# Ten input-projection tiles of a hybrid decoder step in split precision, three convolution tiles on ScalarE and GpSimd

## The chip, the cores and the metric

The kernel runs on the 8 cores of one Trainium2 chip. Each core computes 128 of the 1024 prompt positions and one of the eight sample sequences (4 tokens); no core talks to another. The metric is the device time in microseconds (us) of the slowest core. Before the change it is 294.94 us, the median of three runs (294.56 to 295.73).

## The reference

One layer with parallel branches, all in fp32, with D = 1024 features:

```python
h = _rmsnorm(x, g_mix)
z = h @ w_in + b_in      # a_lin, a_gate (1024 each) | u, v (1536 each) | g_a, g_b (1024 each)
glu = a_lin * jax.nn.sigmoid(a_gate)
ya = _depthwise_causal_conv(concat(conv_prev, glu), conv_w, conv_b)      # 31 taps
ya = jax.nn.silu(_layernorm(ya, ln_a_g, ln_a_b)) @ w_a_out
zb = jax.nn.gelu(zb); u, v = zb[:C_B], _layernorm(zb[C_B:], ln_v_g, ln_v_b)
yb = (u * _chunk_spatial_mix(v, w_s, b_s)) @ w_b_out
m = jax.nn.sigmoid(g_a) * ya + jax.nn.sigmoid(g_b) * yb
x = x + m @ w_o
x = x + jnp.square(jax.nn.relu(_rmsnorm(x, g_ffn) @ w_ff1)) @ w_ff2
x = x + jax.nn.sigmoid(_rmsnorm(x, g_ple) @ w_ple_gate + b_ple_gate) * (p @ w_ple)
```

A final RMSNorm gives y; the kernel also returns the last 30 rows of the conv input and the normalised v.

## The kernel before

**Layout and stages.** Activations lie feature-major: 128 features of one k-tile on the partitions, tokens along the free dimension, N = 132 tokens (128 prompt, 4 sample), or W = 162 where 30 tokens of history precede them. A stage makes tiles of 128 output features; a tile is a run of products, one 128x128 block of weights by 132 or 162 columns each, summed in one PSUM bank. The stages follow each other on TensorE (PE): A (16 tiles, 8 deep, 162 columns: gate and linear half of each GLU tile alternate), V (12 tiles), U (12), GATES (16), B (8 tiles, 12 deep), AO (8), PE (8 tiles, 2 deep), O (8), F1 (32), F2 (8 tiles, 32 deep), G (8). Tiles are numbered through: A is 0 to 15, V 16 to 27, U 28 to 39, GATES 40 to 55, B 56 to 63, AO 64 to 71.

**Weights.** 79 chunks of 16 blocks (1 MB each) pass through a ring of 8 slots (`weights_ring`). SyncE issues chunk c (L384) once chunk c-8 is done with, in order. Chunk 8 is V's first, chunk 28 B's first, chunk 39 O's first.

**Native and split products.** A native product (L431) multiplies fp32 by fp32; the trace has two matmul records for it. A split product needs its chunk converted in halves of 8 blocks: ScalarE writes the high half, fp32r, times 4096 (L624, `w_hi`), and VectorE the remainder in fp16 (L944, `w_lo`). PE then does one fp32r matmul of `w_hi` by high and low part of the activations side by side (L456, twice the columns) and one fp16 matmul of `w_lo` (L464). VectorE adds the two halves of the bank. B, O, F2, three quarters of F1 and half of G are split; A, V, U, GATES and AO are native. `HIGH_AFTER` and `LOW_AT` (L161 to L192) say behind which tile each chunk is converted. The four slots of `w_hi` and `w_lo` lie over buffers of the early stages (`xg`, `sig`, `lin`, `vt`, `wm` and others), so they come free late.

**Around the change.** ScalarE evacuates A's tiles as `sig` and `lin` (L645), V and U with Gelu (L649). GpSimd multiplies them to `glu` (L780). VectorE does the 31 taps of the depthwise conv, one instruction for each tap and tile (L889, L893), for tile pairs (0,1), (2,3), (4,5) ahead of v's LayerNorm and (6,7) in between its steps (`convolve`). v's mean and variance are made by PE with a matrix of ones at fixed tiles, `AUX_AT` (v_mean ahead of tile 32, v_var ahead of 36); ScalarE's squares, root and scaling of v stand behind tiles 32, 35 and 38 (L1124). Until B only four PSUM banks serve as accumulators; the other two hold the conv's partial sums.

**From AO to O.** ScalarE converts O's chunks 39, 40, 41 behind the first AO tiles. VectorE makes each m tile from an AO tile (L997, L1000, cast to fp16 at L937), and from the third on does one low half within each (`low_parts`). ScalarE copies the high part of m (L706), GpSimd makes the low part (L799), and O's first tile needs all eight m tiles: its first seven products run ahead, the eighth waits for the last m tile.

```python
for k in range(KD):    # DVE, stage AO (shortened)
    done(j); m = bank(j) * gate_a      # L997
    next(parts)                        # one low half of an O chunk
    m += gated; m_16 = f16(m)          # L1000, L937
```

## Time and profile before

| Profiled execution | |
|---|---|
| its time; span of its slowest core (core 2); spans of all cores | 296.42 us; 294.7 us; 292.7 to 294.7 us |
| PE busy | 284.9 us (97%) |
| VectorE (DVE) busy | 249.4 us (85%) |
| ScalarE (ACT) busy | 164.9 us (56%) |
| GpSimd (POOL) busy | 56.6 us (19%) |
| HBM read, mean rate | 85.13 MB, 296 GB/s in all |
| granted clock, all cores | 0.993 to 0.999 |

Times are us from the span's start unless a row says ns. The busy time of an engine is the union of its instructions; a matmul's end is modelled, so the pace of PE is read from start to start. In brackets at a row's end stands the idle time of the engine before that row, and what ended it. "SPq" is SyncE's queue, which only issues DMAs. The table's 1.7 us between span and time lie around the execution.

### The profile page before, as it was taken

What the parts mean: (1) busy time and instruction counts of PE and PEld (TensorE: products, weight loads), DVE (VectorE), ACT (ScalarE), POOL (GpSimd) and SP (SyncE); (2) the same over time, 40 slices, a digit from 0 to 9 for tenths busy, and PEclk for the clock granted to TensorE, in tenths of its full rate; (3) what the DMA queues carried; (4) which work ended last, traced back from release to release, by engine and by line L of the source; (5) the groups of instructions that cost most, each with busy time, mean ns of one, the idle gap of its engine ahead of it and who ended that gap; (6) DMA issues with size and microseconds to landing.
All of it is one profiled execution on the core that took longest, in us unless ns stands there. A gap on an engine that the chain in (4) does not pass through costs nothing.

```text
span 294.7 us, 6598 instructions; the slowest of 8 cores (292.7 to 294.7 us)
## 1 busy us (share of the span) xinstructions
PE 284.9 (97%) x2634; PEld 279.4 (95%) x2634; DVE 249.4 (85%) x567; ACT 164.9 (56%) x302; POOL 56.6 (19%) x92
## 2 busy tenths in 40 slices
PE   8899999999999999999999999999999999999992
PEld 8799999999999999999999999999999999999991
DVE  1459999999999856959479689999999999994784
ACT  3322113222358535949063796785859688876383
POOL 1021222100000022000027470353325110021000
PEclk9999999999999999999999999999999999999997
DMA  7999999999999999999999999999999999995001
GB/s 165 311 329 331 350 329 343 334 258 323 341 320 338 374 272 295 324 318 319 325 348 323 299 325 323 321 313 315 331 340 329 340 343 325 351 336 194 0 3 73
DMA packets 13711, 87.16 MB, mean 296 GB/s; under 512 B 1648, under 2 KB 2416, under 8 KB 3824
## 3 DMA queue, kind: packets, MB, share of 16 engines
q1 hardware_dynamic: 12240, 83.70, 86.6%
q10 hardware_dynamic: 1440, 3.04, 3.7%
q8 instruction: 21, 0.34, 0.5%
q14 instruction: 10, 0.08, 0.1%
HBM read 85.13 MB, written 1.60 MB: 294 GB/s over the span
## 4 chain that ended last, share of the span: by engine, by line
DVE 51%; PE 23%; DMA 10%; ACT 6%; issue 6%; POOL 1%; SPq 0%; ACTq 0%; DVEq 0%; POOLq 0%
DVE acc L893 18%; DVE w_lo L944 18%; PE acc L456 10%; DMA weights_ring<-weights_in 7%; PE acc L431 7%; PE acc L464 5%; DMA x<-x_in 3%; DVE halves L1051 3%; ACT w_hi L624 2%; DVE relu L1056 2%; ACT vn L672 2%; DVE sq L832 1%; DVE f L937 1%; DVE vsq L832 1%; PE aux L511 1%
## 5 line engine op out<-in xcount | busy, mean ns | idle before, releaser
L944 DVE SCALAR_TENSOR_TENSOR w_lo<-weights_ring,w_hi 128x1024 f16<-128x1024 f32 x80 | 98.4, 1271 | 2.9 <-ACT w_hi L624 2.9
L431 PE MATMUL acc<-h,weights_ring 128*128 128x132 f32 (+1 forms) x832 | 100.3, 280 | 0.0
L431 PEld LDWEIGHTS acc<-h,weights_ring 128*128 128x128 f32 x832 | 99.4, 189 | 0.0
L624 ACT ACTIVATE w_hi<-weights_ring 128x1024 fp32r<-128x1024 f32 x80 | 79.7, 1047 | 12.9 <-PE acc L464 7.5
L893 DVE SCALAR_TENSOR_TENSOR acc<-glu,taps,acc 128x128 f32<-128x128 f32 x232 | 60.6, 348 | 0.0
L456 PE MATMUL acc<-f_hl,w_hi 128*128 128x264 f32 x256 | 35.4, 290 | 0.2 <-DVE f L937 0.2
L456 PE MATMUL acc<-xg_hl,w_hi 128*128 128x264 f32 x224 | 33.9, 293 | 0.4 <-DVE relu L1056 0.4
L456 PEld LDWEIGHTS acc<-f_hl,w_hi 128*128 128x128 f32 x256 | 32.2, 189 | 0.4 <-POOL f_hl L799 0.4
L456 PEld LDWEIGHTS acc<-xg_hl,w_hi 128*128 128x128 f32 x224 | 28.8, 189 | 0.6 <-DVE relu L1056 0.6
L799 POOL TENSOR_TENSOR f_hl<-f,f_hl 128x264 fp32r<-128x264 f32 x16 | 19.1, 1195 | 34.1 <-ACT f L732 34.1
L431 PE MATMUL acc<-gate_b,weights_ring 128*128 128x132 f32 x160 | 19.3, 278 | 0.1
L431 PEld LDWEIGHTS acc<-gate_b,weights_ring 128*128 128x128 f32 x160 | 18.5, 190 | 0.3 <-ACT gate_b L717 0.3
L799 POOL TENSOR_TENSOR xg_hl<-gate_b,xg_hl 128x132 fp32r<-128x132 f32 x16 | 10.0, 623 | 42.3 <-ACT xg_hl L739 39.5
L464 PE MATMUL acc<-xg,w_lo 128*128 128x132 f16 x224 | 18.0, 222 | 0.0
L464 PE MATMUL acc<-f,w_lo 128*128 128x132 f16 x256 | 17.9, 221 | 0.0
L464 PEld LDWEIGHTS acc<-f,w_lo 128*128 128x128 f16 x256 | 15.0, 97 | 0.8
L799 POOL TENSOR_TENSOR m_hl<-m,m_hl 128x132 fp32r<-128x132 f32 x8 | 7.8, 976 | 40.6 <-ACT m_hl L706 40.5
L431 PE MATMUL acc<-conv,weights_ring 128*128 128x132 f32 x128 | 14.6, 276 | 0.0
L431 PEld LDWEIGHTS acc<-conv,weights_ring 128*128 128x128 f32 x128 | 14.5, 190 | 0.0
L731 ACT ACTIVATE f_hl<-relu 128x264 fp32r<-128x264 f32 x16 | 6.7, 418 | 13.6 <-DVE relu L1056 13.6
L464 PEld LDWEIGHTS acc<-xg,w_lo 128*128 128x128 f16 x224 | 13.0, 97 | 1.3
L456 PE MATMUL acc<-gb_hl,w_hi 128*128 128x264 f32 x96 | 13.7, 291 | 0.0
(132 smaller groups left out, 335.1 us busy)
## 6 DMA issues: line engine op xcount, KB each, us to landing
weights_ring<-weights_in SPq DMA_DIRECT2D x77, 1024.0 KB, 16.1
weights_ring<-first_tiles_in SPq DMA_DIRECT2D x4, 512.0 KB, 9.8
v_out<-vn ACTq DMA_DIRECT2D x1, 792.0 KB, 10.3
wm<-ws_t_in ACTq DMA_DIRECT2D x1, 512.0 KB, 9.7
bs_p<-bs_p_in ACTq DMA_DIRECT2D x1, 512.0 KB, 19.1
x<-x_in SPq DMA_DIRECT2D x1, 324.0 KB, 3.8
x<-x_in ACTq DMA_DIRECT2D x1, 324.0 KB, 8.7
y_out<-m SPq DMA_DIRECT2D x1, 264.0 KB, 2.1
```

Source lines behind the costliest of these rows:

```text
L431: last = pe.matmul(bank(j, n), w, operand(k), start=k == 0, stop=k == depth - 1)
L456: pe.matmul(bank(j, 2 * N), w_hi[q % SPLIT_SLOTS][:, n * P:(n + 1) * P], hl(k), start=k == 0, stop=False)
L464: return pe.matmul(bank(j), w_lo[q % SPLIT_SLOTS][:, n * P:(n + 1) * P], low(k), start=False, stop=stop)
L624: act.activation(high, raw, ACT.Copy, scale=UP).then_inc(w_hi_done, 1)
L672: act.activation(vn[:, k, :], vt[:, k, :], ACT.Identity, scale=col(LNV_G, k), bias=col(LNV_B, k)).then_inc(vn_done, 1)
L731: act.activation(f_hl[:, 2 * p:2 * p + 2, 0, :], two_rows(relu, p), ACT.Square)
L799: pool.tensor_tensor(hl[:, :, 1, :], rows, hl[:, :, 0, :].bitcast(F32), ALU.subtract).then_inc(done, 1)
L832: dve.tensor_tensor(out, a, b, ALU.add).then_inc(folded, 1)
L893: dve.scalar_tensor_tensor(out=dst, in0=src, scalar=w, in1=sums[:, i, :], op0=ALU.mult, op1=ALU.add).then_inc(conv_step, 1)
L944: dve.scalar_tensor_tensor(out=lower, in0=raw, scalar=UP, in1=high.bitcast(F32), op0=ALU.mult, op1=ALU.subtract).then_inc(w_lo_done, 1)
L1051: dve.tensor_reduce(source, banks.rearrange("p b (s t) -> p b t s", s=2), AX_X, ALU.add).then_inc(summed, 1)
L1056: dve.scalar_tensor_tensor(out=two_rows(relu, p), in0=source, scalar=0.0, in1=over_tiles(inverse_rms, 2), op0=ALU.max, op1=ALU.mult).then_ ...
```

## The change

Five chunks of A (3 to 7, tiles 6 to 15) are split products with 162 columns. Their `w_hi` and `w_lo` use split slots 2 and 3 in turn; ScalarE makes the high halves behind tiles 3, 5, 6, 8 and 10, VectorE the low halves in its own order. h itself is split: high part by ScalarE (`h_hl`), low part by GpSimd between its first and second GLU tile, fp16 copy by VectorE (`h_16`). VectorE adds the two halves of each bank into one of four rows (`a_rows`), from which ScalarE evacuates. These chunks' ring slots are released by the low half, not by the tile.

Conv tiles 2, 6 and 7 leave VectorE: ScalarE multiplies each tap (`prod`, 93 instructions of 128x128, spread 3 behind each of A's tiles 11 to 15, 5 behind each of V's first ten tiles, 4 behind each of U's until they are done); GpSimd adds eight taps at a time and then folds. Tile 7's adds wait until the sum for v's variance is done. VectorE does the other five tiles in a new order. v_mean and v_var go to tiles 31 and 35, the squares, root and scaling behind 31, 34 and 37. `taps` moves into the buffer of `pt`, whose load moves behind GATES, and evacuating GATES waits until GpSimd's sums are done.

VectorE, from the last scaling of an accumulator to the start of the conv. Before (`acc<-glu,taps` are conv steps):

```order
L863 TENSOR_TENSOR acc<-acc,rstd 128x162 [waits tile_done]
L879 COPY glu<-xa 128x8x30 [waits hist_loaded,taps_loaded]
L889 TENSOR_SCALAR acc<-glu,taps 128x128 [waits glu_done,hist_placed]
L889 TENSOR_SCALAR acc<-glu,taps 128x128 [waits glu_done]
L893 SCALAR_TENSOR_TENSOR acc<-glu,taps,acc 128x128 [waits conv_step] x58
L893 SCALAR_TENSOR_TENSOR conv<-glu,taps,acc 128x128 [waits conv_step] x2
L889 TENSOR_SCALAR acc<-glu,taps 128x128 [waits glu_done] x2
```

After, where `h_78` is the fp16 copy, `w_lo` rows are low halves of A's chunks, `a_rows` rows add a bank's halves:

```order
L995 TENSOR_TENSOR acc<-acc,rstd 128x162 [waits tile_done]
L1007 TENSOR_SCALAR h_78<-h 128x1296 [waits h_done]
L1013 COPY glu<-xa 128x8x30 [waits hist_loaded,taps_loaded]
L1027 TENSOR_SCALAR acc<-glu,pt 128x128 [waits glu_done,taps_loaded,hist_placed]
L1027 TENSOR_SCALAR acc<-glu,pt 128x128 [waits glu_done]
L1031 SCALAR_TENSOR_TENSOR acc<-glu,pt,acc 128x128 [waits conv_step] x4
L1039 SCALAR_TENSOR_TENSOR w_lo_96<-weights_ring,w_hi_97 128x1024 [waits w_hi_done] x2
L1031 SCALAR_TENSOR_TENSOR acc<-glu,pt,acc 128x128 [waits conv_step] x8
L1039 SCALAR_TENSOR_TENSOR w_lo_98<-weights_ring,w_hi_99 128x1024 [waits w_hi_done]
L1049 TENSOR_REDUCE a_rows<-acc 128x162 [waits tile_done]
L1039 SCALAR_TENSOR_TENSOR w_lo_98<-weights_ring,w_hi_99 128x1024 [waits w_hi_done]
L1049 TENSOR_REDUCE a_rows<-acc 128x162 [waits tile_done]
```

The first 6 conv steps are followed by the first chunk's two low halves, and after 8 more steps low halves and bank sums alternate up to A's end.

ScalarE, at the start of V. Before:

```order
L645 ACTIVATE lin<-acc,cols 128x162 [waits tile_done]
L649 ACT_TABLE_LOAD
L649 ACTIVATE vt<-acc,cols 128x132 [waits tile_done]
L654 DMA wm<-ws_t_in 128x1024
L655 DMA ws<-ws_s_in 128x192
L656 DMA bs_p<-bs_p_in 128x1024
L657 DMA bs_s<-bs_s_in 128x48
L658 DMA pt<-p_in 128x264
L649 ACTIVATE vt<-acc,cols 128x132 [waits tile_done] x11
L661 DMA window_out<-pe_out 128x480 [waits window_copied]
```

After (`prod` rows are single taps of the conv):

```order
L724 ACTIVATE lin<-a_rows,cols 128x162 [waits early_summed]
L707 ACTIVATE prod<-glu,pt 128x128 x3
L743 ACT_TABLE_LOAD
L743 ACTIVATE vt<-acc,cols 128x132 [waits tile_done]
L748 DMA wm<-ws_t_in 128x1024
L749 DMA ws<-ws_s_in 128x192
L750 DMA bs_p<-bs_p_in 128x1024
L751 DMA bs_s<-bs_s_in 128x48
L707 ACTIVATE prod<-glu,pt 128x128 x5
L743 ACTIVATE vt<-acc,cols 128x132 [waits tile_done]
L707 ACTIVATE prod<-glu,pt 128x128 x5
```

Between every two evacuations of V now stand five products, and the load of `pt` is gone from this place.

GpSimd, behind the last GLU tile. Before:

```order
L786 COPY pe_out<-glu 128x240 [waits glu_done]
L788 COPY pe_out<-glu 128x240 [waits hist_placed]
L791 AFFINE_SELECT wm<-wm 128x1024 [waits wm_loaded]
L796 MEMSET ws 128x12x3 [waits ws_loaded]
L796 MEMSET ws 128x12x2
L796 MEMSET ws 128x12
L799 TENSOR_TENSOR gb_hl<-gb,gb_hl 128x3x132 [waits gb_hi_done] x4
```

After:

```order
L911 COPY pe_out<-glu 128x240 [waits glu_done]
L913 COPY pe_out<-glu 128x240 [waits hist_placed]
L887 TENSOR_TENSOR prod<-prod 128x1024 [waits products_made]
L887 TENSOR_TENSOR prod<-prod 128x1024 [waits side_added,products_made]
L887 TENSOR_TENSOR prod<-prod 128x896 [waits side_added,products_made]
L890 TENSOR_TENSOR prod<-prod 128x512 [waits side_added]
L892 TENSOR_TENSOR prod<-prod 128x256 [waits side_added]
L894 TENSOR_TENSOR conv<-prod 128x128 [waits side_added]
L923 AFFINE_SELECT wm<-wm 128x1024 [waits wm_loaded]
L928 MEMSET ws 128x12x3 [waits ws_loaded]
...
L887 TENSOR_TENSOR prod<-prod 128x1024 [waits products_made,total_done]
```

Six adds of one conv tile stand ahead of the masking of `wm`, six of the next behind it (left out), and the third tile's first add, the last row, waits for a sum of VectorE (`total_done`).

The diff, cut to its core:

```diff
+EARLY_SPLIT = (3, 4, 5, 6, 7)
+EARLY_SLOTS = (2, 3)
...
-AUX_AT = {"v_mean": 32, "v_var": 36, "turn0": 42, "turn1": 42, "turn2": 43,
+AUX_AT = {"v_mean": 31, "v_var": 35, "turn0": 42, "turn1": 42, "turn2": 43,
...
-    return stage in SPLIT_STAGES
+    return stage in SPLIT_STAGES or c in EARLY_SPLIT
...
+EARLY_HIGH_AT = (3, 5, 6, 8, 10)
...
+SIDE_TILES = (2, 6, 7)
+DVE_TILES = tuple(k for k in range(KD) if k not in SIDE_TILES)
+TAP_GROUP, PROD_ROWS = 8, 5
...
+            pe.wait_ge(h_lo_done, KD // X_PIECE)
+            pe.wait_ge(h_16_done, 1)
+            for i in EARLY_TILES:
+                split_product("A", i, lambda k: h_hl[:, k].rearrange("p s t -> p (s t)"), lambda k: h_16[:, k, :], None, W)
...
+                        earlier = SIDE_GROUPS * n + group - PROD_ROWS
+                        if at == 0 and earlier >= 0:
+                            tile, row = divmod(earlier, SIDE_GROUPS)
+                            act.wait_ge(side_added, SIDE_SUMS * tile + (row or SIDE_SUMS))
...
+                            made = act.activation(dst, src, ACT.Copy, scale=w)
...
+                    if j in EARLY_TILES:
+                        act.wait_ge(early_summed, EARLY_TILES.index(j) + 1)
+                        act.activation(dst[:, i, :], early_row(j), func, bias=col(bias, i), scale=DOWN).then_inc(made, 1)
...
+                    high_parts(HIGH_AFTER.get(j, []))
+                    if j > EARLY_HIGH_AT[-1]:
+                        side_products(3)
...
-                    act.dma_start(pt[:, :, :], io["p"]).then_inc(p_loaded, 16)
...
+                if i < KB - 2:
+                    side_products(5)
...
+                side_products(4)
+            act.wait_ge(side_added, SIDE_SUMS * len(SIDE_TILES))
...
+            act.dma_start(pt[:, :, :], io["p"]).then_inc(p_loaded, 16)
...
+                pool.tensor_tensor(sums[:, 0:count, :], sums[:, 0:count, :], row[:, 0:count, :], ALU.add).then_inc(side_added, 1)
...
+            for n in range(len(SIDE_TILES)):
+                if n == 2:
+                    pool.wait_ge(total_done, 3)
+                for group in range(1, SIDE_GROUPS):
+                    add_products(n, group)
...
+            taps_of((0, 1), 3)
+            low_half(0, 0)
+            low_half(0, 1)
+            taps_of((0, 1), 4)
+            for q in range(1, N_EARLY):
+                for part in range(2):
+                    low_half(q, part)
+                    early_sum(EARLY_TILES[2 * q - 2 + part])
+            taps_of((0, 1), 3)
+            early_sum(EARLY_TILES[-2])
+            taps_of((0, 1), 3)
+            early_sum(EARLY_TILES[-1])
+            taps_of((0, 1), TAPS - 13)
+            taps_of((3, 4, 5), 10)
...
-V_SQUARE_AT, V_ROOT_AT, VN_AT, TURN_AT = 32, 35, 38, 41
+V_SQUARE_AT, V_ROOT_AT, VN_AT, TURN_AT = 31, 34, 37, 41
```

## Rows read from the trace of the kernel before

**Rows 1.** core 2 by stretches: us, busy us by engine, PEclk, DMA share, GB/s

```profile
18.00:48.00 30.00, 30.00 (x223) 30.00 (x222) 27.89 (x106) 6.79 (x15) 7.17 (x22) 1.00 1.00 339
...
100.00:126.00 26.00, 26.00 (x226) 25.79 (x225) 18.78 (x33) 14.47 (x26) 4.12 (x4) 1.00 1.00 314
126.00:149.00 23.00, 23.00 (x240) 22.54 (x240) 14.48 (x30) 10.53 (x18) 0.47 (x1) 1.00 1.00 321
```

**Rows 2.** PE in order of time: start, us, operation, count [idle before <-releaser]

```profile
13.05 6.78 PE L431 MATMUL acc<-xg,weights_ring 128*128 128x162 f32 x48
19.67 0.58 PE L431 MATMUL acc<-h,weights_ring 128*128 128x162 f32 x3
...
83.10 0.49 PE L489 MATMUL aux<-total,ones_b 128*128 128x132 f32 x2 [0.42 <-DVE total L845]
...
161.12 1.10 PE L456 MATMUL acc<-m_hl,w_hi 128*128 128x264 f32 x7
...
162.87 0.39 PE L456 MATMUL acc<-m_hl,w_hi 128*128 128x264 f32 x1 [0.22 <-POOL m_hl L799]
...
209.73 1.21 PE L456 MATMUL acc<-xg_hl,w_hi 128*128 128x264 f32 x8
...
211.23 1.21 PE L456 MATMUL acc<-xg_hl,w_hi 128*128 128x264 f32 x8
```

**Rows 3.** the chain that ended last, 127 to 162 us: start, us, what

```profile
127.75 21.10 DMA weights_ring<-weights_in
...
148.93 1.07 ACT w_hi L624
...
160.31 1.13 DVE w_lo L944
```

**Rows 4.** ScalarE of core 2, the first conversion for O

```profile
148.93 2.01 ACT L624 ACTIVATE w_hi<-weights_ring 128x1024 fp32r<-128x1024 f32 x2 [2.76 <-DMA weights_ring<-weights_in]
```

**Rows 5.** ScalarE of core 0, the same conversion

```profile
145.22 1.99 ACT L624 ACTIVATE w_hi<-weights_ring 128x1024 fp32r<-128x1024 f32 x2
```

**Rows 6.** SyncE's waits: line, waited for: us in total, times, longest

```profile
SPq L384 <- PE acc L431: 157.1, 37, 10.2
```

**Rows 7.** groups by line: xcount | busy us, mean ns | idle before

```profile
L944 DVE SCALAR_TENSOR_TENSOR w_lo<-weights_ring,w_hi 128x1024 f16<-128x1024 f32 x80 | 98.4, 1271 | 2.9 <-ACT w_hi L624 2.9
L624 ACT ACTIVATE w_hi<-weights_ring 128x1024 fp32r<-128x1024 f32 x80 | 79.7, 1047 | 12.9 <-PE acc L464 7.5 <-DMA weights_ring<-weights_in 5.0
...
L1051 DVE TENSOR_REDUCE halves<-acc 128x264 f32<-128x528 f32 x12 | 8.3, 696 | 0.0
...
L978 DVE TENSOR_REDUCE halves<-acc 128x132 f32<-128x264 f32 x8 | 3.4, 429 | 4.5 <-PE acc L464 4.5
```

**Rows 8.** VectorE in order of time: conv steps, v first sum

```profile
26.82 10.42 DVE L893 SCALAR_TENSOR_TENSOR acc<-glu,taps,acc 128x128 f32<-128x128 f32 x40
...
72.68 0.98 DVE L832 TENSOR_TENSOR vsq<-vt 128x792 f32<-128x792 f32 x1
...
74.63 0.30 DVE L845 TENSOR_TENSOR total<-vsq 128x132 f32<-128x132 f32 x1
```

**Rows 9.** ScalarE in order of time: v's last tile, scaled copies

```profile
67.95 0.37 ACT L649 ACTIVATE vt<-acc,cols 128x132 f32<-128x132 f32 x1 [1.43 <-PE acc L431]
...
173.56 0.39 ACT L718 ACTIVATE xg_hl<-u,cols 128x132 fp32r<-128x132 f32 x1
173.85 0.39 ACT L717 ACTIVATE gate_b<-u,cols 128x132 f32<-128x132 f32 x1
```

**Rows 10.** GpSimd in order of time, alone and beside VectorE

```profile
106.20 1.03 POOL L799 TENSOR_TENSOR gb_hl<-gb,gb_hl 128x396 fp32r<-128x396 f32 x1 [43.82 <-ACT gb_hl L682]
...
160.27 1.51 POOL L799 TENSOR_TENSOR m_hl<-m,m_hl 128x132 fp32r<-128x132 f32 x1 [0.57 <-ACT m_hl L706]
162.35 0.46 POOL L799 TENSOR_TENSOR m_hl<-m,m_hl 128x132 fp32r<-128x132 f32 x1 [0.57 <-ACT m_hl L706]
```

More of the change, by code:

```diff
@@ L191 @@
         HIGH_AFTER.setdefault(_high, []).append(_q)
-    for _part in range(2):
+    for _part in range(len(_low)):
         LOW_AT.setdefault(_low[_part], []).append((_q, _part))
@@ L239, in build @@
             w_hi.append(sb(f"w_hi{slot}", [CHUNK_W * P], F32R))
-        early_slots = 2
         assert place["next"] >= end
@@ L896, in _, with convolve @@
-            for pair in range(3):
-                convolve(pair, 0, TAPS)
+            steps, last_step = {"n": 0}, {}
+            def convolve(k, count):
+                row = sums[:, DVE_TILES.index(k), :]
+                for _ in range(count):
+                    step, tap = last_step.get(k, (0, -1))
+                    tap += 1
+                    src, w = glu[:, k, tap:tap + CHUNK], taps[:, k, tap:tap + 1]
+                    if tap == 0:
+                        dve.wait_ge(glu_done, 2 * (k + 1))
+                        dve.tensor_scalar(row, src, w, taps[:, k, TAPS:TAPS + 1], ALU.mult, ALU.add).then_inc(conv_step, 1)
+                    else:
+                        dve.wait_ge(conv_step, step)
+                        dst = conv[:, k, 0:CHUNK] if tap == TAPS - 1 else row
+                        dve.scalar_tensor_tensor(out=dst, in0=src, scalar=w, in1=row, op0=ALU.mult, op1=ALU.add).then_inc(conv_step, 1)
+                    steps["n"] += 1
+                    last_step[k] = steps["n"], tap
@@ new lines, in low_half, with early_sum @@
+            def low_half(q, part):
+                high, lower, raw = split_part(q, part)
+                dve.wait_ge(w_hi_done, 2 * q + part + 1)
+                dve.scalar_tensor_tensor(out=lower, in0=raw, scalar=UP, in1=high.bitcast(F32),
+                                         op0=ALU.mult, op1=ALU.subtract).then_inc(w_lo_done, 1)
+            def early_sum(j):
+                n = EARLY_TILES.index(j)
+                if n >= 4:
+                    back = EARLY_TILES[n - 4]
+                    dve.wait_ge((sig_done, lin_done)[back % 2], back // 2 + 1)
+                done(j)
+                dve.tensor_reduce(early_row(j), bank(j, 2 * W).rearrange("p (s t) -> p t s", s=2), AX_X, ALU.add).then_inc(early_summed, 1)
@@ new lines, in taps_of @@
+            def taps_of(tiles, count):
+                for _ in range(count):
+                    for k in tiles:
+                        convolve(k, 1)
+            dve.wait_ge(taps_loaded, 16)
+            taps_of((0, 1), 3)
[6 more added lines that the diff above has]
+                    early_sum(EARLY_TILES[2 * q - 2 + part])
@@ L941, in low_parts @@
                 for q, part in LOW_AT.get(j, []):
[L942 to L945 removed]
+                    low_half(q, part)
                     yield
```

187 lines of the change are left out of this document (125 added, 62 removed).

## The prediction

> **What bounds the kernel now.** I read the stretches first, then PE in order of time, then the chain of waits and the few places where an engine waits for DMA, and last the groups, for prices. The stretches [rows 1] show two resources full at once: PE is busy in 30.00 of 30.00 us, 26.00 of 26.00 and 23.00 of 23.00, at a granted clock of 1.00 (the upper level, 2.4 GHz), and the DMA share is 1.00 in the same three. PE in order of time [rows 2] has hardly a gap: 0.42 us ahead of v_var at 83.10, and 0.22 us ahead of the record at 162.87, the eighth product of O's first tile, which waits for the last tile of m. So time taken off PE in A comes forward as far as O's first tile at once; what happens there is the question.
>
> The chain [rows 3] answers it. Weights issued at 127.75 are under way for 21.10 us, to 148.85; ScalarE's first conversion for O starts at 148.93 and VectorE is on the chain with O's low halves until the last starts at 160.31. ScalarE had been idle for 2.76 us before that conversion, and the weights ended it [rows 4]. From landing to O's eighth product 162.87 - 148.85 = 14.0 us go by, and VectorE fills them: six tiles of m, one low half in each. So O is reached twice at nearly the same moment: by PE at 161.12 [rows 2], and by stream, ScalarE and VectorE. On core 0 the conversion starts at 145.22 and waits for nothing [rows 5]; that core has room there, core 2, the slowest, has none.
>
> **The change, part by part.** The working is against the profiled execution, 296.42 us: core 2's span of 294.7 us and 1.7 around it. It lies 1.5 above the median, 294.94; I carry the difference over.
>
> *PE in A.* Three native tiles of 162 columns take 19.67 - 13.05 = 6.62 us, 2.21 each; a split tile of the same depth with 132 columns takes 211.23 - 209.73 = 1.50 [rows 2]. No row shows a split with 162. If its time grows with the columns it is 1.50 x 162/132 = 1.84, and ten tiles give back 10 x (2.21 - 1.84) = 3.7 us. The ends: 7.1 if the 1.50 stayed, 0 if it cost what native does. I take 3.7, scaled from the nearest row, since the native row is of another type.
>
> *Feeding the split tiles.* A chunk is two tiles, 3.7 us of PE. VectorE needs for it two low halves at 1.27 and two bank sums; a sum over 528 takes 696 ns and one over 264 takes 429 [rows 7], so over 324 about 0.49. That is 3.5 us, 0.2 less than PE takes. ScalarE needs two high halves at 1.05 and two evacuations at some 0.4 (0.37 for 132 columns [rows 9]), 2.9 us. The steady part fits. The first chunk has no lead: high half, then low half, must pass before tile 6 can end, and 14 conv steps stand around its low halves. I charge 1.0 us (0 to 2.3, one high and one low half in full). A gains 2.7 us.
>
> *GpSimd in A.* Its four low parts of h, 324 wide, stand ahead of the second GLU tile. From 1.03 us for 396 columns and 0.46 for 132 [rows 10], 2.16 ns a column, they cost 0.9 each, 3.5 together, beside PE's tiles 4 and 5 (4.4 us). They cost nothing, or up to 1 us if VectorE gets in their way.
>
> *VectorE before v's mean.* A conv step costs 10.42/40 = 0.26 us [rows 8]. Ahead of v's first sum stand 92 steps instead of 186: -24.5. Added: ten low halves (12.7), ten bank sums (4.9), the fp16 copy of h (no row; at most 1). Net 5.9 to 6.9 less, so VectorE reaches that sum at about 66.3 instead of 72.68 and could end it at 68.6 instead of 74.93 [rows 8]. PE, 2.7 us earlier and asking one tile (1.8) sooner, wants it 4.5 us earlier, at about 70.5. This fits if v's last tile is there: ScalarE made it at 67.95 + 0.37 [rows 9].
>
> *ScalarE in V.* A scaled copy comes every 0.29 to 0.30 us [rows 9]; five and one evacuation make 1.85, against 1.80 of PE a tile. Over ten tiles it falls 0.5 behind. With four banks PE feels that only when it is four tiles (7.2 us) behind, so I cost it at nothing. If that cover is used up, by a wait for GpSimd's adds, v's last tile comes late; queued behind a waiting product are V's evacuations, and PE and VectorE wait for those (a rival below).
>
> *GpSimd's adds.* By 2.16 ns a column the adds of 1024, 1024, 896, 512, 256 and 128 cost 2.4, 2.4, 2.1, 1.3, 0.7 and 0.5: 9.4 us a conv tile, 28 in all. GpSimd stood idle for 43.82 us before 106.20 [rows 10], so this is hidden; the third tile's adds stand behind v's variance.
>
> *The rest.* Aux tiles: 31 and 35 follow the earlier VectorE. pt's load moves behind GATES; it is wanted only at stage PE, just ahead of O: 0.
>
> *Sum up to O:* PE arrives 2.7 us earlier (limits: 3 later to 7.1 earlier), at 158.4 on core 2.
>
> *At O.* Its eighth product still waits for landing + 14.0 us. The edit takes nothing out of those 14: the same six low halves and casts. So the gain is only what chunk 39 lands earlier. Ends: 0, if the stream was full anyway (DMA share 1.00, at 314 and 321 GB/s [rows 1]); and 3.1 us, if earlier slots lift both stretches to the 339 GB/s of 18 to 48 us: 26 x 25 + 23 x 18 = 1064 KB, over 339. The share of 1.00 is the nearer row; I take 0.7. PE then stands idle for 2.7 - 0.7 = 2.0 us ahead of O's eighth product. Cores with room, like core 0, gain the full 2.7, but the slowest sets the time.
>
> Profiled: 296.42 - 0.7 = 295.7; for the median 294.94 - 0.7 = 294.2.
>
> **The rivals.** *The stream follows.* SyncE waited 157.1 us for PE in 37 waits [rows 6]: each slot is refilled when PE lets go of it, so an earlier PE issues earlier. If the 314 GB/s come from that, chunk 39 lands up to 3.1 us earlier, PE's 2.7 decide, and the time is 292.2. For it: the lower rates. Against it: a share of 1.00 leaves an earlier issue nothing to use. The Trainium skill (HBM Reference, Specifications) gives each of two streaming cores about 358 GB/s. By that page there is room above 314 and this rival would be right; the row at 339 is the most that a stretch here shows.
>
> *v's sums behind GpSimd's adds.* One low part of m takes GpSimd 0.46 us alone and 1.51 beside VectorE's low half [rows 10]: one holds the other up. If an add of 2.4 us is running as v's first sum starts, VectorE loses up to 2.4 there and 1.3, 0.7 and 0.5 at its next three instructions, 4.9 in all. With ScalarE's product held for GpSimd, some 2 us more, v's sum ends near 68.6 + 6.9 = 75.5, PE leaves v_mean 5.0 late, and reaches O 5.0 - 2.7 = 2.3 us later than before: 297.2. It decides as soon as the sum is over 4.6 us late (1.9 of slack, then 2.7). Against it: conv steps read their partial sums from PSUM and need not collide; the third tile waits. The Trainium skill (SBUF — State Buffer, Who interferes with whom) says that a VectorE instruction with two SBUF inputs and a GpSimd instruction that reads SBUF exclude each other for a whole instruction. By that rule, with which the 1.51 agrees, the 4.9 is what an unlucky meeting costs; conv steps stay out of it.
>
> *The clock falls at O.* If PE's new wait drops the clock to the lower of its two levels, 1.2 GHz, a tile of 1.50 us takes 3.0 until it is back. No row shows how long that lasts; for two tiles it is 3 us, an estimate: 294.2 + 3.0 = 297.2. Against it: the wait is 2 us, broken by seven products, and the granted clock stands at 1.00 in every stretch read [rows 1]. The Trainium skill (TensorE: Matmul & The Clock Gate, HAM oscillation) says that a long enough wait does this; no run here shows it yet.
>
> *Nothing gained in A.* If a 162-column split costs what native does, PE arrives no earlier: 294.9, the same verdict as the forecast.
>
> **How the numbers follow.** Forecast (held at O; the last rival is in it) 0.52, stream follows 0.26, v's sums 0.17, clock 0.05. This kernel's runs spread so that 0.5%, 1.5 us, is about what can be told from no change: faster is under 293.5, slower over 296.4. Faster: 0.9 of the second case and 0.2 of the first, 0.34. Slower: 0.75 of the third and fourth and 0.05 of the first, 0.19. Same: 0.47. The likeliest case alone spans 293.0 to 295.4 (gain at O 1.9 to -0.5). The range goes on to 291.9, the second case, and to 296.9, most of the third.
>
> **What would show it.** Right: tiles 6 to 15 at 1.84 us from start to start and V begun 2 to 3 us earlier; ScalarE's first conversion for O ended by weights again, within 1 us of 148.9, after a longer idle time; PE idle 1.5 to 3 us ahead of O's eighth product; F1 and F2 begun within 1 us of before. Wrong: chunk 39 landed 2 us or more earlier and O moved with it; or PE idle at v_mean or v_var by more than 1.5 us; or a granted clock under 1.00 in O.

## The result, and the profile after

The changed kernel takes 296.97 us (median of 4 runs, 296.74 to 297.67), the kernel before 294.96 (294.56 to 295.73): a ratio of 1.0069, interval 1.0043 to 1.0096, so 2.0 us slower. The forecast was 294.2 with a range up to 296.9, and a change of at most 0.5% as likeliest. Both missed: the time lies just outside the range, and it moved the other way. The profiled execution took 297.05 us; its slowest core is core 7, with a span of 295.3 us. In the experiments e1 to e8 and e13 to e18 below all cores, those of the kernel before too (322 to 336 us), stood at a granted clock of 0.82 to 0.92 and PE never waited at v's sum, so only durations on VectorE and GpSimd are used from them; in five of e9's six runs two cores stood at about 0.90 (317.0 to 318.0 us), and only the other six cores are used.

PE in order of time, core 7 of the changed kernel (start, us, operation, count, idle time before it and its releaser), answers to [rows 2]:

```profile
24.40 1.45 PE L503 MATMUL acc<-h_hl,w_hi 128*128 128x324 f32 x8
...
26.35 1.42 PE L503 MATMUL acc<-h_hl,w_hi 128*128 128x324 f32 x8
...
28.15 1.42 PE L503 MATMUL acc<-h_hl,w_hi 128*128 128x324 f32 x8
30.14 0.75 PE L511 MATMUL acc<-h,w_lo 128*128 128x162 f16 x8 [0.57 <-DVE w_lo L1039]
...
43.38 27.36 PE L478 MATMUL acc<-h,weights_ring 128*128 128x132 f32 x240
74.02 0.81 PE L536 MATMUL aux<-total,ones_b 128*128 128x132 f32 x2 [3.28 <-DVE total L977]
74.62 8.64 PE L478 MATMUL acc<-h,weights_ring 128*128 128x132 f32 x64
83.10 0.39 PE L536 MATMUL aux<-total,ones_b 128*128 128x132 f32 x2
...
99.15 0.66 PE L549 MATMUL aux<-ident,vn 128*128 128x128 f32 x4 [0.38 <-ACT v_tok L774]
```

The split tiles start 28.15 - 26.35 = 1.80 us apart, against 2.21 for the native ones in [rows 2], and PE waits once, 0.57 us in tile 8, for the first low half of the second chunk; the first chunk's own low half cost some 0.14 us in tile 6 (25.80 - 24.40 = 1.40 from its high to its low products, against 27.61 - 26.35 = 1.26 in tile 7, rows of the same view). V begins at 43.38, 30.3 us after the product for the first norm (13.10); before, that was 12.67 to 46.15 (13.05 + 15 x 2.207), 33.5 us. So A gave back 3.2 us. Then PE stands idle for 3.28 us ahead of v's mean (74.02), and v's variance follows 9.1 us later (83.10), where before it was 8.1 (74.98 to 83.10 [rows 2]), some of it idle, with the same four tiles between.

VectorE of the changed kernel, core 7, and GpSimd beside it (same columns):

```profile
55.78 7.06 DVE L1031 SCALAR_TENSOR_TENSOR acc<-glu,pt,acc 128x128 f32<-128x128 f32 x27
62.75 6.95 DVE L1074 TENSOR_TENSOR sq<-glu,pt 128x248 f32<-128x248 f32 x4
...
73.67 0.29 DVE L977 TENSOR_TENSOR total<-vsq 128x132 f32<-128x132 f32 x1
...
81.89 4.74 DVE L1031 SCALAR_TENSOR_TENSOR acc<-glu,pt,acc 128x128 f32<-128x128 f32 x18
...
87.55 3.25 DVE L1089 TENSOR_TENSOR vt<-vt,rstd 128x1584 f32<-128x1584 f32 x1
```

```profile
62.01 2.36 POOL L887 TENSOR_TENSOR prod<-prod 128x1024 f32<-128x1024 f32 x1 [1.71 <-ACT prod L707]
64.60 4.82 POOL L887 TENSOR_TENSOR prod<-prod 128x1024 f32<-128x1024 f32 x2 [0.23 <-ACT prod L707]
...
82.05 7.08 POOL L887 TENSOR_TENSOR prod<-prod 128x1024 f32<-128x1024 f32 x3 [9.17 <-DVE total L977]
```

VectorE in the kernel before, core 2, the same three places; it answers to [rows 8]:

```profile
69.92 1.39 DVE L900 TENSOR_TENSOR sq<-glu,taps 128x248 f32<-128x248 f32 x4
...
82.96 3.71 DVE L893 SCALAR_TENSOR_TENSOR acc<-glu,taps,acc 128x128 f32<-128x128 f32 x14
...
87.58 1.81 DVE L916 TENSOR_TENSOR vt<-vt,rstd 128x1584 f32<-128x1584 f32 x1
```

The conv steps kept their price beside GpSimd's adds: the 18 from 81.89 on, beside the first two long adds of tile 7, took 4.74 us, 0.26 each, like the 27 ahead of the samples. The samples' part of the conv did not: its four products (`sq<-glu`) read two SBUF tiles, and beside the three long adds of conv tile 6 they took 6.95 us instead of 1.39. They begin at 62.75, in the first of the three, and end at 69.70, just behind the third (64.60 + 4.82). Scaling v (`vt<-vt,rstd`), which meets the adds of tile 7, took 3.25 instead of 1.81. This is the Trainium skill's rule (SBUF — State Buffer, Who interferes with whom) that was weighed in the prediction, an exclusive lock for a whole instruction, and the trace agrees with it. What the prediction got wrong is which instructions would meet. On all eight cores the first add of tile 6 begins 0.74 to 0.76 us ahead of the products, and they take 6.92 to 6.96.

By stretches, core 7 of the changed kernel (us, busy us by engine, PEclk, DMA share, GB/s), beside [rows 1]:

```profile
18.00:48.00 30.00, 29.43 (x250) 28.11 (x249) 29.18 (x62) 21.40 (x42) 16.39 (x27) 1.00 1.00 340
70.00:74.00 4.00, 0.74 (x7) 0.54 (x5) 3.86 (x7) 1.63 (x6) 2.73 (x3) 0.98 1.05 351
74.00:77.50 3.50, 3.48 (x17) 3.48 (x18) 3.50 (x10) 1.32 (x5) 0.00 (x0) 0.54 0.94 302
77.50:82.00 4.50, 4.50 (x43) 4.50 (x42) 4.25 (x12) 4.10 (x11) 0.00 (x0) 1.00 0.98 330
100.00:126.00 26.00, 26.00 (x226) 25.80 (x225) 17.92 (x35) 14.43 (x26) 4.11 (x4) 1.00 0.91 292
126.00:149.00 23.00, 23.00 (x240) 22.54 (x239) 15.44 (x28) 12.05 (x21) 0.46 (x1) 1.00 0.94 308
```

In the 3.5 us behind PE's idle time the granted clock is 0.54, near the lower of the two levels (1.2 GHz), then 1.00 again. The kernel before stands at 1.00 there. That long idle time brings the clock down is what the Trainium skill (TensorE: Matmul & The Clock Gate, HAM oscillation) says, and here six of the eight cores show it (0.50 to 0.63 over 3.5 us). Cores 4 and 6 kept 1.00 behind the same 3.28 to 3.29 us: the wait alone does not settle it. DMA is no longer full in the last two stretches, 0.91 and 0.94 against 1.00 in [rows 1].

The chain of waits of the changed kernel, core 7 (start, us, what):

```profile
62.84 6.88 DVE sq L1074 x4
...
81.97 4.66 DVE acc L1031 x18
...
87.55 3.26 DVE vt L1089
...
90.83 4.77 ACT vn L768 x12
...
99.15 0.66 PE aux L549 x4
```

The same of the kernel before, core 2, ahead of [rows 3]:

```profile
54.52 14.98 DVE acc L893 x58
...
83.04 3.62 DVE acc L893 x14
...
87.58 1.82 DVE vt L916
89.42 4.77 ACT vn L672 x12
...
97.47 0.66 PE aux L502 x4
```

Before 62.84 the changed kernel's chain is nearly all VectorE, back to 28.96; then come the samples' products, v's sum, PE's product with it, v's variance, scaling, ScalarE's `vn` and the third transposes. So it was in the kernel before: from 21.84 to 97.47 its chain, too, runs through the conv and v's LayerNorm. The prediction read that chain from 127 us on only. What is gone is its part at O: in the changed kernel the chain goes from PE straight into VectorE's low halves at 150.5, and no DMA of weights stands in it there.

One interval sums it up: from PE's product for v's mean to the third transposes of v (`ident,vn`) the kernel before takes 22.49 us on each of its 8 cores, the changed one 25.0 (25.0 to 25.1 on seven cores, 25.8 on core 5). That it does not vary from core to core says that a chain sets it and not PE; cores 4 and 6, which kept their clock, have the same 25.0. Core 5, whose clock stayed low longest (0.50, then 0.70 over the next 3.5 us), is the one where PE came later than the chain. By the medians of the cores v's mean comes 1.1 us earlier than before (73.22 for 74.30), the third transposes 1.45 later (98.24 for 96.79). From there to the start of the last product it is 190.3 for 190.7, so at the last product some 0.8 us of the 1.45 are left (288.25 for 287.5).

### The profile page after: what moved, and what is told of

Read it like the earlier page. It is cut to its first block, busy times and chain, and to the rows that moved or that the text cites. A ratio compares the mean times of both kernels' runs of the same rounds, so it can differ in the third digit from the quotient of the medians.

```text
span 295.3 us, 6681 instructions; the slowest of 8 cores (293.7 to 295.3 us)
## 1 busy us (share of the span) xinstructions
PE 281.4 (95%) x2634; PEld 274.9 (93%) x2634; DVE 251.1 (85%) x495; ACT 201.4 (68%) x409; POOL 96.4 (33%) x114
## 4 chain that ended last, share of the span: by engine, by line
DVE 45%; PE 34%; issue 6%; ACT 6%; DMA 3%; POOL 3%; ACTq 0%; DVEq 0%; POOLq 0%
DVE w_lo L1039 18%; PE acc L503 14%; PE acc L478 12%; DVE acc L1031 9%; PE acc L511 7%; DMA x<-x_in 3%; DVE halves L1222 3%; DVE sq L1074 2%; DVE relu L1227 2%; ACT vn L768 2%; ACT w_hi L674 2%; DVE f L1111 1%; DVE a_rows L1049 1%; DVE vsq L964 1%; PE aux L558 1%
## 5 line engine op out<-in xcount | busy, mean ns | idle before, releaser
L1039 DVE SCALAR_TENSOR_TENSOR w_lo<-weights_ring,w_hi 128x1024 f16<-128x1024 f32 x90 | 110.8, 1269 | 1.4 <-ACT w_hi L674 1.4
L674 ACT ACTIVATE w_hi<-weights_ring 128x1024 fp32r<-128x1024 f32 x90 | 89.6, 1047 | 9.6 <-PE acc L511 7.5
L478 PE MATMUL acc<-h,weights_ring 128*128 128x132 f32 (+1 forms) x672 | 79.9, 279 | 0.0
L478 PEld LDWEIGHTS acc<-h,weights_ring 128*128 128x128 f32 x672 | 78.8, 192 | 0.1
L1031 DVE SCALAR_TENSOR_TENSOR acc<-glu,pt,acc 128x128 f32<-128x128 f32 x145 | 38.3, 347 | 0.0
L707 ACT ACTIVATE prod<-glu,pt 128x128 f32<-128x128 f32 x90 | 29.0, 397 | 4.6 <-POOL conv L894 4.6
L887 POOL TENSOR_TENSOR prod<-prod 128x1024 f32<-128x1024 f32 (+1 forms) x9 | 20.7, 2295 | 12.9 <-DVE total L977 9.2
L931 POOL TENSOR_TENSOR m_hl<-m,m_hl 128x132 fp32r<-128x132 f32 x8 | 8.9, 1107 | 38.6 <-ACT m_hl L808 38.6
L899 POOL TENSOR_TENSOR glu<-lin,sig 128x158 f32<-128x158 f32 x8 | 5.8, 721 | 28.5 <-ACT lin L730 17.1
```

Source lines behind the costliest of these rows:

```text
L478: last = pe.matmul(bank(j, n), w, operand(k), start=k == 0, stop=k == depth - 1)
L674: act.activation(high, raw, ACT.Copy, scale=UP).then_inc(w_hi_done, 1)
L707: made = act.activation(dst, src, ACT.Copy, scale=w)
L887: pool.tensor_tensor(sums[:, 0:count, :], sums[:, 0:count, :], row[:, 0:count, :], ALU.add).then_inc(side_added, 1)
L931: pool.tensor_tensor(hl[:, :, 1, :], rows, hl[:, :, 0, :].bitcast(F32), ALU.subtract).then_inc(done, 1)
L1031: dve.scalar_tensor_tensor(out=dst, in0=src, scalar=w, in1=row, op0=ALU.mult, op1=ALU.add).then_inc(conv_step, 1)
```

## The experiments

**Is it GpSimd?** Two kernels: the samples' conv moved behind v's sum (`e1_samples_late`), and tile 6's adds made one column wide (`e3_small_adds`, which so leaves out most of that tile's sums). The second diff shows the grouped adds; two folds are narrowed alike.

```diff
             taps_of((3, 4, 5), 10)
-            (samples: four products, reduce, bias)
+            taps_of((3, 4, 5), 3)
             dve.wait_ge(v_done, KB)
             sum_tiles(vt, N, KB, vsq)
-            taps_of((3, 4, 5), 3)
+            (samples: four products, reduce, bias)
             wait_aux(dve, "v_mean")
```

```diff
-  pool.tensor_tensor(sums[:, 0:count, :], sums[:, 0:count, :], row[:, 0:count, :], ALU.add)
+  w = 1 if n == 1 else CHUNK
+  pool.tensor_tensor(sums[:, 0:count, 0:w], sums[:, 0:count, 0:w], row[:, 0:count, 0:w], ALU.add)
...
```

> The changed kernel with VectorE's work on the samples' conv (four products, a sum, a bias) moved behind v's first sum, and nine conv steps moved ahead in its place. Theory (the port): GpSimd's adds stretched those four products from 1.39 to 6.93 us, PE waited 3.3 us at tile 31 for v's sum, and the clock granted behind that wait was 0.50 and then 0.77, some 2.6 us more. Then v's sum ends at about 70.1 us (bound by V's last evacuation), PE waits under 0.7 us there, the granted clock stays at 1.00, and PE reaches O 5 to 5.5 us earlier. If O is then held by its weights, as forecast, the time is 294 to 295.5; if it is not held, about 291.5. Rival (VectorE simply has too much ahead of the sum, with or without GpSimd): the sum stays at about 72 us or later, and the time at 296 to 297.

> The changed kernel with GpSimd's adds for conv tile 6 made one column wide in each row, so this kernel leaves out most of that tile's sums; number and order of instructions stay. Theory (the port): the samples' four products take 1.4 to 1.8 us instead of 6.9, v's first sum ends at 70 to 70.5, PE waits under 0.7 us, the clock stays at 1.00, the time is as with the samples moved, 291.5 to 295.5. Rival (too much work ahead of the sum, or slow products for another reason): the products keep 5 us or more, the time 296 to 297.

They took 329.25 and 328.89 us (before 334.85). The four products on core 0, first with the samples moved, then in the old place with the small adds, and third in the old place with the adds whole (`e2_fill`, below, measured beside them):

```profile
72.53 1.39 DVE L1077 TENSOR_TENSOR sq<-glu,pt 128x248 f32<-128x248 f32 x4
```

```profile
61.85 1.39 DVE L1075 TENSOR_TENSOR sq<-glu,pt 128x248 f32<-128x248 f32 x4
```

```profile
61.58 6.94 DVE L1077 TENSOR_TENSOR sq<-glu,pt 128x248 f32<-128x248 f32 x4
```

In the old place with nothing but the adds made short, 6.94 us are 1.39 again. So the adds cost the 5.5 us; that VectorE had too much to do is ruled out for these instructions.

Which of the two pays depends on who begins. In `e2_fill` the first add begins ahead of the products on cores 0 and 1 (60.84 against 61.58 on core 0), and they take 6.94 and 7.15 us. On its other six cores the products begin first (62.30 on core 2, its first add at 62.45) and take 1.38 to 1.40; there the three adds wait instead, and take 8.17 us together on core 2, where tile 7's three take 7.08. The same holds for the scaling of v: in `e3_small_adds` it begins at 86.57 on core 0, tile 7's third add at 86.73, and it takes 1.81, the add 3.60 (2.08 for the same add of tile 6 in `e1_samples_late`). In the changed kernel the products lose by those 0.74 us.

**What is the late sum worth?** The kernel with the samples moved, again: `e5_samples_late_again` (329.84 us, before 335.66), with nothing to wait for on PE, and `e9_samples_late_third`.

> The kernel with the samples' conv moved behind v's first sum, once more: in its first run the whole chip stood at a granted clock of 0.81 to 0.89, the kernel before too (334.85 us), and PE was so slow that nothing waited. Of the theory that run showed the four products at 1.39 us in the new place, where GpSimd had stopped, against 6.9 in the old. On an undisturbed chip as expected before: PE waits under 0.7 us at tile 31, the clock behind it stays at 1.00, 294 to 295.5 us if O is held by its weights, about 291.5 if it is not; 296 to 297 by the rival.

> The kernel with the samples' conv behind v's first sum, a third time, on a chip that stands at the upper clock: both runs so far fell on chips at a granted clock of 0.81 to 0.91. Expected as before: PE waits under 0.7 us at tile 31, clock 1.00 behind it, PE at O 5 to 5.5 us earlier than in the changed kernel; 294 to 295.5 us if O is held by its weights, about 291.5 if it is not; 296 to 297 by the rival (too much work on VectorE in any case).

Of `e9_samples_late_third` one time is left, 296.37 us with the kernel before at 294.89, which is too little for a verdict. VectorE of core 2 in the kernel before (the sum's middle steps), then VectorE, PE and one stretch (columns as above) of core 2 of this kernel, with a granted clock of 0.991 over its span:

```profile
73.69 0.90 DVE L832 TENSOR_TENSOR vsq<-vsq 128x396 f32<-128x396 f32 x2
```

```profile
67.20 1.49 DVE L964 TENSOR_TENSOR vsq<-vt 128x792 f32<-128x792 f32 x1 [3.42 <-ACT vt L743]
68.72 2.25 DVE L964 TENSOR_TENSOR vsq<-vsq 128x396 f32<-128x396 f32 x2
71.01 0.49 DVE L977 TENSOR_TENSOR total<-vsq 128x132 f32<-128x132 f32 x1
```

```profile
71.56 0.49 PE L536 MATMUL aux<-total,ones_b 128*128 128x132 f32 x2 [2.20 <-DVE total L977]
...
97.00 0.66 PE L549 MATMUL aux<-ident,vn 128*128 128x128 f32 x4 [0.58 <-ACT v_tok L774]
```

```profile
71.60:75.00 3.40, 3.40 (x21) 3.40 (x22) 3.33 (x7) 2.48 (x9) 0.00 (x0) 0.69 0.98 298
```

The samples are out of the way, and now the sums themselves meet the adds: 0.98, 0.90 and 0.30 us in the kernel before (the first and the last in [rows 8]) became 1.49, 2.25 and 0.49. That is the prediction's rival as it was told, with 2.05 of its 4.9 us. PE still waits for 2.20 us (2.20 to 2.25 on all six cores), and the third transposes come 25.4 us behind v's mean. Behind that wait the clock falls to 0.69 on this core and to 0.53 on core 6; the other four of the six keep 1.00. The expected 0.7 us of waiting was wrong.

**Does the low clock cost the time?** The changed kernel with ten products of constants ahead of the wait (`e2_fill`, `e6_fill_again` and `e12_fill_third` are the same kernel).

```diff
+                    if name == "v_mean":
+                        for _ in range(10):
+                            pe.matmul(aux[:, 1, 0:P], ones_d[:, :], ones_b[:, :], start=True, stop=True)
                     pe.wait_ge(total_done, order.index(name) + 1)
```

> The changed kernel with ten extra products of constants on PE, into the bank that v's mean is about to use, between tile 30 and the wait for v's sum: the wait stays, PE is busy in most of it. Theory (the wait, then the clock): v's sum still ends at 72 to 73.5 us, so the 3.3 us are still lost, but the clock granted behind it stays near 1.00 and 2 to 2.6 us come back: 294.4 to 295. Rival (the low clock behind the wait comes from something else, or costs little): still 0.5 to 0.8 there, time within 0.5 us of 297.

> The kernel with ten products of constants in front of the wait for v's sum, once more, on an undisturbed chip. Theory (the wait, then the clock): the sum still late, the clock behind it near 1.00, 294.4 to 295 us. Rival: 0.5 to 0.8 again, within 0.5 us of 297.

> The changed kernel with ten products of constants in front of the wait for v's sum, on a chip that stands at the upper clock. Theory (a long wait drops the clock): v's sum as late as in the changed kernel, the clock behind it near 1.00, 2 to 2.6 us come back: 294.4 to 295. Rival (low clock for another reason): 0.5 to 0.8 behind it again, and within 0.5 us of 297.

In `e2_fill` and `e6_fill_again` (330.7 and 332.13 us) PE came to the sum after it was made, so neither expectation was put to the test. `e12_fill_third` took 296.32 us, ratio to before 1.0037 (1.0023 to 1.0050). Core 6, its slowest:

```profile
70.32 2.39 PE L543 MATMUL aux<-ones_b,ones_d 128*128 128x128 f32 x20
73.78 0.49 PE L536 MATMUL aux<-total,ones_b 128*128 128x132 f32 x2 [1.06 <-DVE total L980]
...
98.79 0.66 PE L552 MATMUL aux<-ident,vn 128*128 128x128 f32 x4 [0.62 <-ACT v_tok L777]
```

```profile
73.80:77.30 3.50, 3.50 (x31) 3.50 (x32) 3.50 (x10) 1.65 (x6) 0.00 (x0) 1.00 0.98 309
```

The sum is as late as in the changed kernel, 1.06 us of idle time are left, and the clock stays at 1.00, on all eight cores, where the changed kernel lost it on six. So without the idle time of 3.3 us it does not fall. But the price was wrong: 2 to 2.6 us were expected back, and the two intervals allow -0.2 to 2.2 (1.0043 - 1.0050 and 1.0096 - 1.0023, of 295), 0.65 by the medians, 0.9 by the ratios. The third transposes still come 25.0 us behind v's mean, on all cores: while the chain of v runs on VectorE and ScalarE, a faster PE only waits for it later (0.62 us there). On most cores this wait hides the loss of clock: a run's median core spans 294.0 us here and 294.2 in the changed kernel. On the cores that lose most it does not, and the slowest core sets the time: it spans 294.6 here, 295.2 there.

**Does the chain alone hold it?** The samples moved and v's products back at tiles 32 and 36, with the split (`e10_late_32`) and with A native (`e11_late_32_native`).

```diff
-AUX_AT = {"v_mean": 31, "v_var": 35, ...
+AUX_AT = {"v_mean": 32, "v_var": 36, ...
-V_SQUARE_AT, V_ROOT_AT, VN_AT, TURN_AT = 31, 34, 37, 41
+V_SQUARE_AT, V_ROOT_AT, VN_AT, TURN_AT = 32, 35, 38, 41
...
-EARLY_SPLIT = (3, 4, 5, 6, 7)        # e11 only
+EARLY_SPLIT = ()
```

> The kernel with the samples' conv behind v's first sum, and v's products back at tiles 32 and 36 (ScalarE's steps one tile later). With the samples moved alone, the sum still met GpSimd's adds (0.98, 0.90 and 0.30 us became 1.49, 2.25 and 0.49) and PE waited 2.37 us at tile 31, with a granted clock of 0.69 behind it. One tile later PE asks 1.8 us later. Expected by all theories: a wait under 0.7 us, clock 1.00 behind it, PE at O about 4 us earlier than with the samples moved alone, near 157 us. Theory held at O (the forecast): chunk 39 still lands at 144 to 148 us, O's eighth product waits for landing + 14, PE stands idle 2 us or more there on the slowest core, and the time is 293.5 to 295. Rival, the stream follows PE: chunk 39 lands 2 to 3 us earlier, no idle time at O, 291 to 292.5.

> As the kernel with the samples moved and tiles 32 and 36, but A's ten split tiles native again; three conv tiles on ScalarE and GpSimd are all that is left of the change. PE is at V some 4 us later. Held at O: within 1 us of the kernel with the split. Stream follows PE: 3 to 4 us slower than it. By both some 294 to 295.5 us itself.

(The wait of 2.37 us in the first expectation is 2.20 to 2.25 in the trace.) Measured together, with the kernel before at 295.25: 297.09 us (ratio 1.0056, 1.0039 to 1.0073) and 299.02 (1.0126, 1.0108 to 1.0143). The slowest core of each, PE in order of time, core 4 with the split, then core 7 native; and core 4 by stretches:

```profile
72.57 0.49 PE L536 MATMUL aux<-total,ones_b 128*128 128x132 f32 x2 [0.43 <-DVE total L977]
...
97.74 0.66 PE L549 MATMUL aux<-ident,vn 128*128 128x128 f32 x4 [2.26 <-ACT v_tok L774]
```

```profile
72.50:80.00 7.50, 7.43 (x66) 7.43 (x66) 7.36 (x16) 6.98 (x21) 0.00 (x0) 1.00 1.01 313
94.00:97.70 3.70, 1.48 (x14) 1.29 (x12) 3.67 (x15) 3.24 (x8) 0.00 (x0) 1.00 1.00 321
98.00:101.50 3.50, 3.50 (x21) 3.50 (x19) 1.72 (x6) 1.03 (x3) 0.00 (x0) 0.57 0.94 382
```

```profile
74.64 0.49 PE L536 MATMUL aux<-total,ones_b 128*128 128x132 f32 x2
...
99.83 0.90 PE L549 MATMUL aux<-ident,vn 128*128 128x128 f32 x4 [2.26 <-ACT v_tok L774]
```

PE now passes v's mean with 0.43 us of idle time at a clock of 1.00, by the medians of the cores 2.5 us earlier than before (71.78 for 74.30). It does not help: the third transposes come 25.2 us later, at the same time as before (96.96 for 96.79). There PE waits 2.26 us for ScalarE's `v_tok`, the clock falls to 0.57, and this time nothing hides it: from there to the last product it takes 192.0 us by the median of the cores, where the changed kernel takes 190.3 and the one before 190.7. The cores themselves show the price: behind 2.25 to 2.26 us of waiting the clock fell on seven of the eight here, which then take 191.9 to 192.3 us; core 5 kept 1.00 and takes 190.0. In `e11_late_32_native` four fell (191.9 to 192.3) and four did not (190.2 to 190.4). So the lost clock costs 1.5 to 2.3 us in this place. All theories had PE at O near 157 us; on this core it came at 163.1. That was wrong for all of them.

The pair splits the change in two. The split of A is worth 299.02 - 297.09 = 1.9 us of its 3.2, through an earlier last tile of V: v's mean comes at 71.78 instead of 74.32, by the medians. The other part alone (three conv tiles moved, samples behind the sum; h is still split here, for nothing) costs 299.02 - 295.25 = 3.8 us, some 1.9 of which are the clock lost at the transposes on its slowest cores. The difference is the 1.8 us of the kernel with both, near the changed kernel's 2.0.

**What is left open.** Kernels that shorten the chain (two conv tiles on ScalarE and GpSimd, tile 6's last adds behind v's first sum, the samples behind the subtraction; `e13_chain_free`, and with tile 7's steps alternating with the others `e15_chain_free_mixed`) took 317.47 and 323.65 us with the kernel before at 322.67 and 328.87. The start of their edit:

```diff
-SIDE_TILES = (2, 6, 7)
+SIDE_TILES = (2, 6)
...
+                    if n == 1:
+                        pool.wait_ge(total_done, 2)
                     pool.wait_ge(side_added, step)
...
```

> The changed kernel with v's LayerNorm chain cleared: conv tile 7 back on VectorE (two tiles on ScalarE and GpSimd), GpSimd's last three adds of tile 6 behind v's first sum, the samples' conv behind the subtraction of v's mean, v's products at tiles 32 and 36. Theory (the LayerNorm chain is what held PE): v's first sum at about 70 us, the scaling of v at 1.8 us instead of 3.3, no wait over 0.7 us at tiles 32, 36 and the transposes, B begun near 121 us and O reached near 157. Then either O holds it (the forecast): idle time of 2 us or more ahead of O's eighth product, 293.5 to 295 us; or the stream follows: 291 to 292.5. Rival (another engine of the chain is late next): a wait of over 1 us between tile 32 and B remains, 294.5 to 297.

> The kernel with v's LayerNorm chain cleared (two conv tiles on ScalarE and GpSimd, tile 6's last adds behind v's first sum, the samples' conv behind the subtraction, tiles 32 and 36), tile 7's steps now alternating with those of tiles 3 to 5. Expected as of the last pair: v's first sum at about 70 us, the scaling of v at 1.8 us, no wait over 0.7 us from tile 32 to the transposes, O reached near 157 us. Held at O (the forecast): idle time of 2 us or more ahead of O's eighth product, 293.5 to 295 us. Stream follows: 291 to 292.5. Rival (another engine of the chain is late next): a wait of over 1 us between tile 32 and B, 294.5 to 297.

What their traces show of durations, on VectorE of core 2: tile 7's steps in a row (e13), and the scaling of v with GpSimd done (e15).

```profile
65.38 5.06 DVE L1031 SCALAR_TENSOR_TENSOR acc<-glu,pt,acc 128x128 f32<-128x128 f32 x13
```

```profile
88.73 1.81 DVE L1089 TENSOR_TENSOR vt<-vt,rstd 128x1584 f32<-128x1584 f32 x1
```

The scaling is back at 1.81 us, as expected. Whether such a kernel is faster than the one before where PE does wait for v's chain, and whether O's weights hold PE there, no run shows; nor do the pair with A native and the repeats.

> The same with A's ten split tiles native: PE at V some 4 us later. Held at O: within 1 us of the kernel with the split, since that one waits there. Stream follows: 3 to 4 us slower than it. Rival: as far apart as the waits in v's chain leave them, 0 to 2 us.

> The same with A's ten split tiles native. Held at O: within 1 us of the kernel with the split. Stream follows: 3 to 4 us slower than it. Rival: 0 to 2 us.

> The kernel with v's LayerNorm chain cleared and the conv steps alternating, once more. As before: v's first sum at about 70 us, the scaling of v at 1.8 us, no wait over 0.7 us from tile 32 to the transposes, O reached near 157 us at the upper clock. Held at O (the forecast): 2 us or more of idle time ahead of O's eighth product, 293.5 to 295 us. Stream follows: 291 to 292.5. Rival (another engine of the chain is late next): a wait over 1 us between tile 32 and B, 294.5 to 297.

> The kernel with v's LayerNorm chain cleared and the conv steps alternating, a third time. At the upper clock, as before: no wait over 0.7 us from tile 32 to the transposes, O reached near 157 us; held at O 293.5 to 295 us, with 2 us or more of idle time ahead of O's eighth product; if the stream follows 291 to 292.5; if another engine of the chain is late next 294.5 to 297.

They took 322.34, 329.49, 328.12 and 330.95 us, with the kernel before at 322.67, 328.87, 333.94 and 335.38. Three more leave their question open as well: v's products at tiles 32 and 36 without the samples moved, twice (328.94 and 329.54 us), and A native beside the samples moved, at tiles 31 and 35 (335.96), with the kernel before at 334.85, 335.66 and 335.66.

> The changed kernel with v's products back at tiles 32 and 36 and ScalarE's steps one tile later. VectorE is as before, so the sum ends at about 73 us; PE asks for it 1.8 us later and waits some 1.5 us instead of 3.3. Theory (a wait costs itself, and behind a long one the clock falls): the wait of 1.5 us leaves the clock at 1.00, and both the 1.8 us and the 2.6 us of low clock come back: 292.5 to 294.5, held or not at O. Rival (any such wait drops the clock): 0.50 to 0.77 behind it again, and the time 295 to 295.5. Second rival (tile 31 was no cause): 297.

> The kernel with v's products back at tiles 32 and 36, once more, on an undisturbed chip. Theory: a wait of 1.5 us, the clock stays at 1.00, 292.5 to 294.5 us. Rivals: clock down again, 295 to 295.5; tile 31 no cause, 297.

> As the kernel with the samples' conv moved, but A's ten split tiles made native again: three conv tiles on ScalarE and GpSimd alone. It tells whether the time that the split takes off A reaches the end once v's sum is not late. PE reaches V some 4 us later than with the split (10 x (2.21 - 1.81)). Theory held at O (the forecast): both kernels end within 1 us of each other, since O waits for chunk 39's landing + 14 us in the one with the split. Rival, the stream follows PE: this one is 3 to 4 us slower than the one with the split, 294.5 to 295.5 us.

PE had no wait at v's sum in any of them, so they tell nothing of the changed kernel's wait.

## Why the prediction was wrong

*A.* Right. 1.80 us a tile against 1.84, waits of 0.14 and 0.57 in tiles 6 and 8 against a charge of 1.0, 3.2 us back against 2.7. The steady part fits as worked out. GpSimd's low parts of h and the load of `pt` cost PE nothing.

*VectorE before v's mean.* This step failed. It took the four products of the samples at the 1.39 us that they had before, and so had v's sum end at 68.6 us with 1.9 to spare. They took 6.95, the sum ended at 73.96, and PE stood idle for 3.28 us at v's mean, which the prediction had named as a sign of being wrong (over 1.5). The words "so this is hidden", on GpSimd's adds, asked whether GpSimd had time, not which of VectorE's instructions read SBUF twice meanwhile and which side would begin first. Conv steps do not, as the rival's text says, and were indeed untouched; the samples' products stand in the same place of the order and were overlooked.

*GpSimd's adds, again.* That the third tile's adds "stand behind v's variance" was taken as harmless. They stand beside the scaling of v, 1.81 to 3.25 us, and behind this come `vn`, the transposes, and PE. The prediction followed v's chain to its first sum and no further; of the 2.5 us that the chain grew, 1.4 are this, and about 1.0 the conv steps ahead of the reciprocal, 18 in 4.74 us instead of 14 in 3.71. Mending the first step alone does not bring the time back: e10 passes v's mean 2.5 us earlier than the kernel before and still takes 297.09, since its chain behind is as long, 25.2. The split into 1.4 and 1.0 is read off the trace; of a kernel without the two no time stands that could be compared.

*PE's slack.* "So time taken off PE in A comes forward as far as O's first tile at once" was read off PE's small gaps. But the 0.42 us ahead of v_var in [rows 2], and 0.41 us ahead of the third transposes, say that in the kernel before PE already ran at the pace of v's chain in that stretch, and so do its 22.49 us on all eight cores and the chain of waits from 54.52 to 97.47. A small gap with a releaser on another engine is a chain without slack, not a detail. The second of the two gaps, PE of the kernel before, core 2:

```profile
97.47 0.66 PE L502 MATMUL aux<-ident,vn 128*128 128x128 f32 x4 [0.41 <-ACT v_tok L678]
```

*The rivals.* "v's sums behind GpSimd's adds" came true with a chance of 0.17, and its time of 297.2 was 0.2 off, partly by luck: it had the meeting at the sums (which e9 then showed, at 2.05 of the 4.9 us) and put nothing on the chain behind. The falling clock came true as a mechanism at v's mean, not at O, on six of eight cores, and there it is hidden on most of them. "Nothing gained in A" and "the stream follows" are not what happened. The 339 GB/s that bounds the latter was the highest of the rows read, not of the trace: one slice of 7.4 us in the page of before has 374.

*At O.* Not tested. Chunk 39's conversion still begins as its weights land, 148.19 us on core 7, but PE was late itself and O's eighth product followed the seventh without a wait, where 1.5 to 3 us of idle time were foretold; no other core waited there either. F1 began at 174.95 for 173.71. That a gain would be lost there rests on the rows of before alone.

*The size.* By the medians of the cores the third transposes come 1.45 us later and the last product 0.8, against the profiled execution of before, which was itself 1.5 above its median. Over all runs a median core spans 294.2 us in the changed kernel and 292.8 in the one before (measured beside e10), the slowest core of a run 295.2 and 293.5. So some 1.4 of the 2.0 fall on every core, as the longer chain would have it, and the rest on the slowest one; that this rest is the clock lost at v's mean fits the 0.6 us that e12 gave back on the slowest core, but is not shown.

## What to carry to other kernels

Follow a moved stage's consumers to the end of their chain, not to the first join: PE's gain in one stage is worth nothing where a chain of another engine, started at a fixed tile, is as long as PE's work beside it. When work goes to GpSimd, list the VectorE instructions that read two SBUF tiles in the same stretch and charge each with the add that it can meet; free time on GpSimd is no cover, and a start 0.7 us earlier or later decides which side waits. And when a wait on PE appears, look at the granted clock behind it, on every core, then at whether the next wait hides it. Read the chain of waits over its whole length before: the part that the change touches is the part to cost.
